# Turning the first-level matrices on VectorE instead of TensorE in a gated DeltaNet layer

### Which function is being tuned?

```python
def gated_delta_rule_chunked(q, k, v, g, beta):
    ...
    decay = jnp.exp(jnp.where(incl, gc[..., :, None] - gc[..., None, :], -jnp.inf))
    L = jnp.where(strict, jnp.einsum('bnhid,bnhjd->bnhij', k_beta, kc) * decay, 0.0)
    eye = jnp.eye(CHUNK, dtype=jnp.float32)
    rhs = jnp.concatenate([v_beta, k_beta * jnp.exp(gc)[..., None]], axis=-1)
    sol = lax.linalg.triangular_solve(L + eye, rhs, left_side=True, lower=True,
                                      unit_diagonal=True)
    ...
    _, o = lax.scan(step, S0, xs)

def gdn_mixer(h, w_in, conv_w, a_log, dt_bias, norm_w, w_out):
    ...
    o = gated_delta_rule_chunked(q, k, v, g, beta)
    o = o * lax.rsqrt(jnp.mean(o * o, axis=-1, keepdims=True) + EPS) * norm_w.astype(jnp.float32)
    o = o * jax.nn.silu(z.reshape(B, T, GDN_V_HEADS, GDN_HEAD_DIM).astype(jnp.float32))
    return o.reshape(B, T, GDN_VAL_DIM).astype(h.dtype) @ w_out

def swiglu(h, w_gate, w_up, w_down):
    return (jax.nn.silu(h @ w_gate) * (h @ w_up)) @ w_down
```

### What was edited?

VectorE turns each head's `amat` into `aflip`, which lies in the memory of `pmat`, with its own transpose instruction; that one turns each 32x32 block in place and does not move blocks. The mask of the first level keeps only the diagonal and one element beside it within pairs of rows. The mask product then reads `aflip` instead of the PSUM bank. It waits for the turn with a new semaphore, `a_turned`. TensorE's eight transposes in each group are gone, and with them the first two counts of `p_done`; the wait for `vn_done` moves to the first matmul that writes banks 0 and 1. The pair product follows `pmat` as before.

```diff
@@ -257,6 +257,7 @@
         p_at = place[0]
         pmat = sb("pmat", [P, 2, NT, P], F32R)
         fmat = sb("fmat", [P, 2, NT, P], F32R, at=p_at)
+        aflip = sb("aflip", [P, 2, NT, P], at=p_at)
 
         chain_at = place[0]
         x_at = place[0]
@@ -406,6 +407,7 @@
         kt_done = sem("kt_done")
         vt_done = sem("vt_done")
         p_done = sem("p_done")
+        a_turned = sem("a_turned")
         yr_done = sem("yr_done")
         xt_done = sem("xt_done")
         res_done = sem("res_done")
@@ -897,15 +899,6 @@
                             project_out(k)
                         issued[0] += 1
 
-                for a in range(2):
-                    pe.wait_ge(a_done, g * 2 + a + 1)
-                    if g > 0:
-                        pe.wait_ge(vn_done, g * 2 - 1 + a)
-                    for t in range(NT):
-                        mm = nc.tensor.transpose(b4[a][:, t, :], amat[:, a, t, :], ident)
-                    mm.then_inc(p_done, 1)
-
-
                 for n in range(HALVES):
                     i, a = n // 2, n % 2
                     fill(f"half{n}")
@@ -913,6 +906,7 @@
                     if i == 0:
                         pe.wait_ge(ar_done, g * 2 + a + 1)
                         if g > 0:
+                            pe.wait_ge(vn_done, g * 2 - 1 + a)
                             pe.wait_ge(yf_added, g * 2)
                         if g == 1:
                             pe.wait_ge(qterm_done, 1)
@@ -1578,9 +1572,6 @@
                 def beside_level(n):
 
                     if n < 2:
-                        dve.wait_ge(a_done, g * 2 + n + 1)
-                        nc.vector.tensor_tensor(yr[:, n, :, 0, :], amat[:, n, :, :], over_tiles(PAIR), ALU.mult).then_inc(y1_done, 1)
-
                         nc.vector.tensor_tensor(dg[g % 2][:, n, :], ident[:, last_own], dcmat[:, n, NT - 1, last_own],
                                                 ALU.add).then_inc(dg_done, 1)
                     elif n == 2:
@@ -1599,10 +1590,16 @@
 
                 for n in range(HALVES):
                     i, a = n // 2, n % 2
-                    dve.wait_ge(p_done, g * HALVES + n + 1)
-                    if i > 0:
+                    if i == 0:
+                        dve.wait_ge(a_done, g * 2 + a + 1)
+                        nc.vector.transpose(aflip[:, a, :, :], amat[:, a, :, :]).then_inc(a_turned, 1)
+                        dve.wait_ge(a_turned, g * 2 + a + 1)
+                        nc.vector.tensor_tensor(pmat[:, a, :, :], aflip[:, a, :, :], over_tiles(LEVEL0), ALU.mult).then_inc(pm_done, 1)
+                        nc.vector.tensor_tensor(yr[:, a, :, 0, :], amat[:, a, :, :], over_tiles(PAIR), ALU.mult).then_inc(y1_done, 1)
+                    else:
+                        dve.wait_ge(p_done, g * (HALVES - 2) + n - 1)
                         dve.wait_ge(yr_done, g * HALVES + n - 1)
-                    nc.vector.tensor_tensor(pmat[:, a, :, :], b4[a][:, :, :], over_tiles(LEVEL0 + i), ALU.mult).then_inc(pm_done, 1)
+                        nc.vector.tensor_tensor(pmat[:, a, :, :], b4[a][:, :, :], over_tiles(LEVEL0 + i), ALU.mult).then_inc(pm_done, 1)
                     evac_with(f"half{n}")
 
                     for kind, t in HOP_HALF:
```

### What does the profiler show before the change?

How to read it: one execution, slowest core, us unless ns; L and a number is a source line. 1 busy time by engine, 2 the same in 40 slices (tenths; PEclk the granted TensorE clock), 3 DMA queues, 4 the chain that set the end, 5 groups by cost and what they waited for, 6 DMA issues and landing times.

```text
span 481.7 us, 7816 instructions; the slowest of 8 cores (477.9 to 481.7 us)
## 1 busy us (share of the span) xinstructions
PE 461.3 (96%) x2887; PEld 346.5 (72%) x2887; DVE 308.2 (64%) x630; ACT 267.2 (55%) x663; POOL 143.5 (30%) x139
## 2 busy tenths in 40 slices
PE   1999999999999999999999999999999999999996
PEld 1666676688888888898898888888887775233432
DVE  2965769367959895885988589599857753100000
ACT  4626338942695488369459746945875662121111
POOL 1443006342831651393156237316300200000000
PEclk9999999999999999999999999999999999999999
DMA  7984992995301211120121111001507959999980
GB/s 205 362 293 134 348 327 76 315 331 224 110 2 44 86 47 45 44 88 6 40 64 69 46 44 46 1 0 45 175 1 232 310 201 316 336 337 333 352 312 22
DMA packets 10485, 76.71 MB, mean 159 GB/s; under 512 B 1168, under 2 KB 1616, under 8 KB 6992
## 3 DMA queue, kind: packets, MB, share of 16 engines
q1 hardware_dynamic: 10448, 76.22, 47.2%
HBM read 75.92 MB, written 0.29 MB: 158 GB/s over the span
## 4 chain that ended last, share of the span: by engine, by line
PE 78%; ACT 5%; DMA 4%; DVE 3%; issue 1%; POOL 0%; DVEq 0%; ACTq 0%
PE bank L694 23%; PE bank L935 10%; PE bank L1076 8%; PE bank L928 7%; PE bank L1097 4%; DMA dcmat<-decay_rows 4%; PE bank L744 3%; PE bank L962 3%; PE bank L853 2%; PE bank L706 2%; PE bank L860 2%; ACT yr L1274 2%; PE bank L832 2%; PE bank L948 2%; PE bank L756 1%; PE bank L971 1%
## 5 line engine op out<-in xcount | busy, mean ns | idle before, releaser
L1274 ACT CAST yr<-bank 128x512 fp32r<-128x512 f32 (+1 forms) x224 | 107.0, 534 | 78.8 <-PE bank L935 78.7
L694 PE MATMUL bank<-h_hi,wlo 128*128 128x512 f32 x192 | 86.7, 452 | 10.0 <-DVE wlo L1388 8.4
L1605 DVE TENSOR_TENSOR pmat<-bank,cst 128x512 fp32r<-128x512 f32 x112 | 76.1, 681 | 6.0 <-PE bank L905 3.2
L935 PE MATMUL bank<-yr,pmat 128*128 128x256 f32 (+1 forms) x448 | 74.9, 290 | 2.1 <-ACT yr L1274 0.7
L694 PE MATMUL bank<-h_hi,whi 128*128 128x512 f32 x192 | 76.8, 400 | 0.0
L694 PE MATMUL bank<-h_lo,whi 128*128 128x512 f32 x192 | 76.3, 397 | 0.0
L655 POOL CAST whi<-wraw 128x512 fp32r<-128x512 f32 x47 | 35.6, 757 | 116.5 <-PE bank L694 94.1
L928 PEld LDWEIGHTS bank<-pmat,yr 128*128 128x128 f32 x384 | 54.4, 190 | 20.0 <-DVE pmat L1605 8.7
L935 PEld LDWEIGHTS bank<-yr,pmat 128*128 128x128 f32 x448 | 59.9, 191 | 8.6 <-issue 6.0
L657 POOL TENSOR_TENSOR wlo<-wraw,whi 128x512 fp32r<-128x512 f32 x47 | 64.9, 1382 | 3.8
L928 PE MATMUL bank<-pmat,yr 128*128 128x128 f32 x384 | 56.9, 270 | 1.0 <-ACT yr L1274 0.6
(11 more groups left out here) (216 smaller groups left out, 746.5 us busy)
## 6 DMA issues: line engine op xcount, KB each, us to landing
big<-in_wide_tiles SPq DMA_DIRECT2D x6, 2048.0 KB, 18.1
wraw<-in_kv_tiles SPq DMA_DIRECT2D x23, 512.0 KB, 3.7
late<-in_ffn_tiles SPq DMA_DIRECT2D x5, 2048.0 KB, 14.3
big<-in_out_tiles SPq DMA_DIRECT2D x4, 2048.0 KB, 19.3
big<-in_ffn_tiles SPq DMA_DIRECT2D x4, 2048.0 KB, 16.7
late<-in_down_tiles SPq DMA_DIRECT2D x3, 2048.0 KB, 20.4
dcmat<-decay_rows SPq DMA_DIRECT2D x8, 512.0 KB, 3.8
last<-in_ffn_tiles SPq DMA_DIRECT2D x2, 2048.0 KB, 17.9
```

What stands on the lines that cost most here:

```text
L694: mm = nc.tensor.matmul(bank[stream_bank(st)][:, :], w[m % RING][:, k % HALF, :], r[:, k, :], start=(k == 0 and j == 0), stop=(k == KD - 1 ...
L935: mm = nc.tensor.matmul(dst, pmat[:, a, t, :], src, start=True, stop=True)
L1274: op = nc.scalar.copy(yr[:, a, 2 * hf:2 * hf + 2, lo_half:hi_half, :], pair[:, :, lo_half:hi_half, :])
L1605: nc.vector.tensor_tensor(pmat[:, a, :, :], b4[a][:, :, :], over_tiles(LEVEL0 + i), ALU.mult).then_inc(pm_done, 1)
```

### How fast was the old version?

| what | value |
| --- | --- |
| time, median of 3 runs | 484.29 us (483.84 to 485.56) |
| the profiled execution, span of its slowest core | 481.7 us |
| PE busy | 461.3 us, 96% |
| PEld busy | 346.5 us |
| DVE busy | 308.2 us, 64% |
| ACT busy | 267.2 us |
| POOL busy | 143.5 us |

### What was expected?

TensorE was taken to bound the kernel, busy 41.46 of 41.7 us a group. Removal gains nothing; seven hand-overs of about 0.85 us add 6.0 us, less a little: 489.8 us, 8 chances in 10 between 486.5 and 494.0.

### Did it help?

Slower: a run takes 1.6% more time than it did.

| | before | after |
| --- | --- | --- |
| time, median | 484.65 us (483.84 to 485.56) | 491.81 us (490.98 to 493.28) |
| ratio, 95% interval | | 1.0164 (1.0135 to 1.0194) |
| slowest core's span in the profiled execution | 481.7 us | 489.2 us |
| PE busy | 461.3 us | 458.5 us |
| DVE busy | 308.2 us | 315.1 us |

The kernel is 7.2 us slower. It came out inside the forecast range of 486.5 to 494.0 us, 2.0 us above the 489.8 us predicted. The number of PE instructions fell by 64, and its time did not turn into speed.

The account below looks back on a forecast made before the run.

Parts of the forecast that it names:

- The removal buys nothing: At the hand-over, dropping eight transposes (1.04 us a group) gains nothing: the fill awaits the streaming bank, group one awaits qtok.
- The turn lies on the path: Before the first-level matmul, a turn of 0.6 us plus under 0.1 us wait makes pmat 0.65 us later; TensorE waits.
- The second head's turn: Behind the pair product, a second turn of 0.67 us, mostly covered by TensorE's own work, adds 0.2 us.
- The estimate of 0.85 us a hand-over: At each of seven hand-overs the kernel loses about 0.85 us, 6.0 us in all, less a little in the last group.
- No idle time later in a group to give it back: Later in each group TensorE, busy 41.46 of 41.7 us, has no idle time to make up the delay.
- The way to a faster kernel that was named: Streaming bank emptied earlier, fill moves up under the turn, half of 8.3 us kept: 480.5 us; faster by over 0.5%: 0.08.

### Why was the prediction right, and where it fell short?

The measured change was from 484.65 to 491.81 us, slower by 7.2 us; 489.8 us had been forecast.

**The main cause.** Turning the first head's matrix on VectorE puts one operation of 0.70 us into the chain from the previous group's last result to the next group's first-level matmul, on which TensorE waits. Half of the loss is that. With TensorE's transposes put back beside VectorE's turns, unread, the kernel took 488.1 us (3.5 us over the kernel before). The other half, the 3.7 us from there to 491.8, is TensorE's clock, which falls to half behind some hand-overs, where TensorE was idle. The turn and the missing transposes are both needed for that: with the transposes back no core shows a fall, and with the transposes gone and no turn at all there was none either and the time was 484.3 us, that of before.

The halves are those of the slowest core, which sets the time. Averaged over the eight cores and all executions the span grew from 480.6 us to 485.0 with turns and transposes, and to 486.9 without the transposes: 4.3 us for the turns and 1.9 for the clock.

**The removal buys nothing: right.** The forecast said that the fill behind the transposes waits for VectorE to empty the one streaming bank, so that eight transposes less (1.04 us a group) leave a hole. The hole was there, 0.78 us of waiting for that very operation, and the fill started 1.06 us behind the start of the last group's last matmul with and without them. In the first group too: there half of the turn of q waited 0.43 us for ScalarE's `qtok` on core 0, much as the forecast had it.

**The turn lies on the path: right, with its size.** Estimated 0.6 us and under 0.1 us for the wait on its own result; the turn takes 0.704 us and its product starts 0.73 us behind the turn's start. The Trainium skill, VectorE: DVE Perf Modes, section "Rules for kernel authors", calls VectorE's own transpose the fastest for 32x32 blocks, and the section "The three transpose paths" says that it turns just those blocks. The piece here is larger, 128x512 in fp32, or 64 such blocks: it took 0.70 us on VectorE, while eight tiles of 128x128 took 1.04 us on TensorE, that is 0.52 us for the same four. For this size and type TensorE was the faster one.

**The second head's turn: the term was too large.** 0.2 us a hand-over had been put down for it. Leaving it out moved the usual period from 42.45 to 42.39 us, so it costs 0.06 us; TensorE's own half step covers it. Over the whole kernel leaving it out gained little too: 488.1 us with it and 487.7 without it, both with TensorE's transposes put back. The estimate of 0.85 us a hand-over met 0.80 us all the same, since the first turn was dearer than estimated.

**"No idle time later in a group to give it back": not quite.** The forecast had read one period of 41.7 us, the time from one group's first pair product to the next one's, on one core. Of 48 periods of the kernel before, 13 were 42.1 to 42.5 us long. In these a convolution tap of VectorE had met GpSimd's products on `dcmat` and taken about twice its 0.74 us or more, so that `pmat` came late. In the kernel with both the turns and the transposes only one of 48 is clear of the usual length (42.75 us), and no tap at that place is long, so these 13 did not grow by 0.8 us. The second head's turn brings that about: it delays a small sum of VectorE's, `dg`, for which the next `dcmat` transfer waits, so that this transfer is issued 0.76 us later in the period, and GpSimd's products begin behind the tap. With that turn left out, all else alike but for the chip, ten of 48 periods had the long tap again. From group 1 to group 7 the kernel with both turns and transposes takes 254.65 us a core against 251.03: 3.6 us, and six times 0.80 would be 4.8. The cores that had the most long periods lost least: the slowest over these groups went from 253.1 to 254.9 us, the fastest from 249.9 to 254.6. So the path's part came out at 3.5 us over the whole kernel, where 6.0 had been summed.

**The clock: the step that was missing.** The forecast looked at TensorE's idle time only as time in which nothing is gained. In the changed kernel it waits 0.78 us ahead of the fill and 0.58 us behind it, and is busy 1.35 of 2.70 us. Behind 12 of the 48 hand-overs into groups 1 to 6 the granted clock fell from 1.00 to 0.50 (2.4 to 1.2 GHz), and most of these periods were about 1.5 us longer (43.99 us against 42.45). With the transposes put back TensorE waits just once, and there is no fall in the groups on any core of the profiled execution. With the turns left out it waits 0.79 us ahead of the fill and not behind it, and there is no fall either. 12 falls on eight cores are 12 x 1.54 / 8 = 2.3 us a core; the slowest of the eight, which sets the time, had two in the profiled execution, and in the other three executions its mean granted clock was 0.989, 0.981 and 0.986, against 0.992 for the mean of all cores, so it seems to have had more of them than the mean there too. The Trainium skill, TensorE: Matmul & The Clock Gate, section "Terms", reckons the penalty of a throttled stretch as its length times the share of the clock that is lost. By that rule the clock measured in four short stretches around one fall on core 0 (0.96 over 0.5 us, 0.50 over 3.0 us, 0.63 over 0.5 us, and 1.00 ahead of them) gives an estimate of 0.5 x 0.04 + 3.0 x 0.50 + 0.5 x 0.37 = 1.7 us for one fall; its period grew by 1.54 us, so the trace agrees to within 0.2 us.

So the forecast's direction and range held by two errors that cancelled in part: the path cost 2.5 us less than summed, and the clock cost 3.7 us that the sum did not have.

**The way to a faster kernel that was named,** that the bank would be emptied earlier, did not come about. VectorE began to empty it 0.32 us behind the start of the group's last matmul in both kernels (core 5), as it waits for the window's last fill and not for the transposes.

### What carries over to other kernels?

Before work is taken off the busiest engine, look at what stands behind it there: if that waits for something else, which ends at the same time as the removed work, the work was free, and what replaces it on another engine must not lengthen the chain. A busy share of 99% did not mean that every piece of work was worth its length. Idle time opened on TensorE can also cost clock, so small unread work in a hole can be cheaper than the hole; both parts are told apart by the period from stage to stage and its granted clock, core by core.

### What did the runs show of the hardware that had not been expected?

- Short holes of TensorE were enough for the granted clock to fall to half. In the changed kernel ten falls came behind the 40 hand-overs with two holes, 0.78 and 0.58 us, about 1 us apart; two came behind the eight with 32 one-column matmuls in 1.10 us and then one hole of 0.72 us. The kernel with the first hole alone had no fall behind 40 hand-overs, and neither had the one with the second alone. Which hand-overs are hit differs from core to core (core 0 at 153 and 197 us, core 3 at 326 us); why, and why the kernel without the second turn had 16 falls and not 12, was not settled.
- Adding 64 unread transposes of TensorE made a kernel faster: 491.8 to 488.1 us, and 496.2 to 487.7 us.
- VectorE's transpose of 128x512 fp32 takes 0.70 us, its product of two SBUF operands of that size 0.69 us.
- VectorE's three-operand tap of 128x512 takes 0.74 us alone. Where it began up to half a microsecond behind the start of the first of GpSimd's products on `dcmat` it took 1.34 to 1.86 us, and longer the closer it came (1.34 us at 0.50 behind, 1.66 at 0.18, 1.83 at 0.00). Where the tap came first (core 0 of the kernel before, tap at 200.79, product at 200.88 us) it kept its 0.74 us, and GpSimd's product took 1.81 us instead of 1.29.
- Whether such a meeting costs time hangs on which tap it hits: at 6.4 us into a period it made the period 0.3 to 0.9 us longer, one tap later it cost nothing (42.47 us with a tap of 1.55 us). A turn of 0.70 us on VectorE moved the one to the other.
